# Mean squares of state space groups and latents: squares added first, then one product with ones

### What does this kernel compute?

```python
def gated_group_rms_norm(y, z, w, groups):
    g = y * jax.nn.silu(z.astype(jnp.float32))
    gg = g.reshape(shp[:-1] + (groups, shp[-1] // groups))
    gg = gg * lax.rsqrt(jnp.mean(gg * gg, axis=-1, keepdims=True) + RMS_EPS)
    return gg.reshape(shp) * w
```

```python
    q = (rms_norm_2(c_q, q_norm_w) @ uq_w).reshape(bsz, seq, MLA_N_HEADS, MLA_QK_DIM)
    kv = (rms_norm_2(c_kv, kv_norm_w) @ ukv_w).reshape(bsz, seq, MLA_N_HEADS, MLA_NOPE_DIM + MLA_V_DIM)
```

### What was edited?

For groups 0 to 6 a new step "gq" adds the second tile of squares to the first, in place, on GpSimd, and g3 is one product with on256 that waits for it. Group 7 keeps its two products. For the latents VectorE adds the tiles at the head of its part of "lt" (two sums for q, one for kv), and TensorE's part is one product with on1. The waits on the roots now use one semaphore, a_rs, in place of three.

The new step takes the empty second slot in a turn, so the other steps of a turn stay where they were. Outside of a turn there is no empty slot: the side of the weave gets one step longer, and g3 and g4 of group 6 and g4 of group 7 move relative to the projections. For group 7 the step "gq" puts nothing on any engine but is counted by the weave.

```diff
+        def summed(g):
+
+            return g < 7
...
+            slots = [("open", ("lv", k0), "ps"), ("close", ("ls", k0), [("p_lt", 1)])]
+            for k in range(k0 + 1, k1):
+                slots.append(("close", ("ls", k), [("d_lsum", k - k0)]))
...
+            "gq": lambda g: ({"g_gq": 1}, [("close", ("gs", g, 1), [("g_gq", 0)])]) if summed(g) else ({}, []),
...
-            return chain(*(emits(kind, g) for kind in ("g2", "g3", "g4")))
+            return chain(*(emits(kind, g) for kind in ("g2", "gq", "g3", "g4")))
...
-            for parts in ((tail,), (), (scan,), (scan,), (tail, scan), (scan,), (scan, tail), (scan,), (scan,), (scan,)):
+            for parts in ((tail,), (tail,), (scan,), (scan,), (tail, scan), (scan,), (scan, tail), (scan,), (scan,), (scan,)):
...
             def g3(g):
                 o_ = taken(e, "gv", g)
+                if summed(g):
+                    e.wait_ge(*on("g_gq", "gq", g))
+                    mm(o_[:, :], on256[:, :], slot("gs", g, 0)[:, :], True, True).then_inc(S("p_gv"), 1)
+                    return
                 for a in range(2):
                     e.wait_ge(*on("a_gs", "g2", g, i=a + 1))
                     mm(o_[:, :], on256[:, :], slot("gs", g, a)[:, :], a == 0, a == 1).then_inc(S("p_gv"), 1)
...
-                for k in range(k0, k1):
-                    e.wait_ge(*on("a_ls", "lq", k))
-                    mm(o_[:, :], on1[:, :], slot("ls", k)[:, :], k == k0, k == k1 - 1).then_inc(S("p_lt"), 1)
+                e.wait_ge(*on("d_lsum", "lt", k0))
+                mm(o_[:, :], on1[:, :], slot("ls", k0)[:, :], True, True).then_inc(S("p_lt"), 1)
...
             def lt(k0):
                 k1 = {0: 3, 3: 5}[k0]
+                total = slot("ls", k0)
+                for k in range(k0 + 1, k1):
+                    e.wait_ge(*on("a_ls", "lq", k))
+                    if k > k0 + 1:
+                        e.wait_ge(*on("d_lsum", "lt", k0, i=k - k0 - 1))
+                    tt(total[:, :], total[:, :], slot("ls", k)[:, :], ALU.add).then_inc(S("d_lsum"), 1)
...
+            def gq(g):
+                if not summed(g):
+                    return
+                total = slot("gs", g, 0)
+                e.wait_ge(*on("a_gs", "g2", g))
+                tt(total[:, :], total[:, :], slot("gs", g, 1)[:, :], ALU.add).then_inc(S("g_gq"), 1)
```

More of the change, by code:

```diff
@@ L773, in program @@
                               ("close", ("y", g, 1), [("d_gy", 3)]), ("open", ("gs", g, 1), "tmp")]),
-            "g3": lambda g: ({"p_gv": 2, "a_gr": 2},
+            "gq": lambda g: ({"g_gq": 1}, [("close", ("gs", g, 1), [("g_gq", 0)])]) if summed(g) else ({}, []),
+            "g3": lambda g: ({"p_gv": 1 if summed(g) else 2, "a_rs": 2},
                              [("open", ("gv", g), "ps"), ("close", ("gs", g, 0), [("p_gv", 1)]),
-                              ("close", ("gs", g, 1), [("p_gv", 2)]), ("open", ("gr", g), "tmp"),
-                              ("close", ("gv", g), [("a_gr", 1)])]),
+                              *([] if summed(g) else [("close", ("gs", g, 1), [("p_gv", 2)])]),
+                              ("open", ("gr", g), "tmp"), ("close", ("gv", g), [("a_rs", 1)])]),
             "g4": lambda g: ({"d_gn": 2, "a_yh": 2, "d_yl": 2},
@@ L1970, in order_of @@
             def order_of(sem, step):
-                return {"a_rs": 1, "a_lr": 1, "a_gr": 1}[sem]
+                return {"a_rs": 1}[sem]
             def init():
@@ L2313, in g3 @@
                 e.wait_ge(*on("p_gv", "g3", g))
-                rsqrt(buf[:, :], slot("gv", g)[:, :], EPS2, "a_gr", ("g3", g)).then_inc(S("a_gr"), 1)
+                rsqrt(buf[:, :], slot("gv", g)[:, :], EPS2, "a_rs", ("g3", g)).then_inc(S("a_rs"), 1)
             def g4(g):
@@ L2333, in lt @@
                 e.wait_ge(*on("p_lt", "lt", k0))
-                rsqrt(buf[:, :], slot("lv", k0)[:, :], EPS2, "a_lr", ("lt", k0), 1.0 / (128 * (k1 - k0))).then_inc(S("a_lr"), 1)
+                rsqrt(buf[:, :], slot("lv", k0)[:, :], EPS2, "a_rs", ("lt", k0), 1.0 / (128 * (k1 - k0))).then_inc(S("a_rs"), 1)
                 for k in range(k0, k1):
@@ L2829, in g4 @@
                 gy, rg = slot("GY", g), slot("gr", g)
-                e.wait_ge(*on("a_gr", "g3", g))
+                e.wait_ge(*on("a_rs", "g3", g))
                 for a in range(2):
@@ L2839, in lt @@
                 k1 = {0: 3, 3: 5}[k0]
+                total = slot("ls", k0)
[4 more added lines that the diff above has]
+                    tt(total[:, :], total[:, :], slot("ls", k)[:, :], ALU.add).then_inc(S("d_lsum"), 1)
                 name = "mla_q_norm_w_2" if k0 == 0 else "mla_kv_norm_w_2"
                 buf = slot("lr", k0)
-                e.wait_ge(*on("a_lr", "lt", k0))
+                e.wait_ge(*on("a_rs", "lt", k0))
                 for k in range(k0, k1):
@@ L2940, in g0 @@
                     tt(ec, ec, CTs[g % 2][:, cc].unsqueeze(1).to_broadcast([128, 4, 128]), ALU.mult).then_inc(S("g_ec"), 1)
-            play(dict(init=init, split=split, db=db, ss=ss, g0=g0))
+            def gq(g):
[4 more added lines that the diff above has]
+                tt(total[:, :], total[:, :], slot("gs", g, 1)[:, :], ALU.add).then_inc(S("g_gq"), 1)
+            play(dict(init=init, split=split, db=db, ss=ss, g0=g0, gq=gq))
         memory = memT.rearrange("(k p) t -> p k t", p=128)
```

6 lines of the change are left out of this document (2 added, 4 removed).

### What did one profiled run look like?

The page is one execution under the profiler, slowest core; times in us unless marked ns, Lnnn a source line. Parts: engine busy times, 40 slices in busy tenths (PEclk is TensorE's granted clock), DMA queues, the critical chain, the costliest instruction groups (busy, mean ns, idle before and its releaser), DMA issues.

```text
span 1725.6 us, 23302 instructions
## 1 busy us (share of the span) xinstructions
PE 1695.9 (98%) x8976; PEld 1369.7 (79%) x8976; DVE 864.3 (50%) x1769; ACT 769.7 (45%) x1319; POOL 746.3 (43%) x1001
## 2 busy tenths in 40 slices
PE   8999899999999999999999999999999999999998
PEld 8977667977988888888877777877788777787876
DVE  6498863533631212215656666166554554535445
ACT  6564743542642323214454455155444553534434
POOL 5454412422465555542445555455541433324430
PEclk9999999999999999999999999999999999999999
DMA  7423001211223232222212211221221211212201
GB/s 301 169 95 102 25 1 49 77 71 50 74 100 108 85 100 95 98 86 70 86 65 74 74 59 64 98 68 55 77 81 54 86 65 51 66 61 77 75 26 58
DMA packets 24806, 137.02 MB, mean 79 GB/s; under 512 B 2511, under 2 KB 5839, under 8 KB 11000
## 3 DMA queue, kind: packets, MB, share of 16 engines
q1 hardware_dynamic: 24696, 135.53, 23.0%
HBM read 133.40 MB, written 2.12 MB: 79 GB/s over the span
## 4 chain that ended last, share of the span: by engine, by line
PE 88%; DVE 6%; ACT 4%; issue 1%; DMA 0%; SPq 0%; DVEq 0%; ACTq 0%
PE ps L1452 84%; PE ps L1456 3%; PE ps L1460 1%; ACT whi L1958 1%; DVE LG L2400 1%; DVE tmp L2400 0%; ACT L1958 0%; ACT tmp L1958 0%; DVE XL L2475 0%; ACT XH L1958 0%; DVE XL L2471 0%; DVE mb L2403 0%; DMA MEM<-memT 0%; DVE LNS L2431 0%; DVE BL L2836 0%
## 5 line engine op out<-in xcount | busy, mean ns | idle before, releaser
L2909 POOL TENSOR_TENSOR wlo<-raw,whi 128x256 fp32r<-128x256 f32 (+1 forms) x916 | 669.9, 769 | 804.7 <-ACT whi L1958 804.5
L1958 ACT ACTIVATE whi<-raw 128x2048 fp32r<-128x2048 f32 (+4 forms) x135 | 231.5, 1718 | 192.7 <-PE ps L1452 184.7
L1452 PE MATMUL ps<-XH,whi 128*128 128x512 f32 (+1 forms) x1176 | 299.2, 375 | 4.0 <-ACT XH L1958 3.8
L1452 PE MATMUL ps<-XL,whi 128*128 128x512 f32 (+1 forms) x1176 | 281.5, 361 | 0.1
L1452 PE MATMUL ps<-XH,wlo 128*128 128x512 f32 (+1 forms) x1176 | 280.6, 360 | 0.0
L1452 PEld LDWEIGHTS ps<-XH,whi 128*128 128x128 f32 x1176 | 201.6, 190 | 43.4 <-ACT XH L1958 6.3
L1452 PEld LDWEIGHTS ps<-XL,whi 128*128 128x128 f32 x1176 | 205.1, 189 | 35.1 <-DVE XL L2475 0.3
L1452 PEld LDWEIGHTS ps<-XH,wlo 128*128 128x128 f32 x1176 | 204.7, 189 | 34.1
L2502 DVE TENSOR_TENSOR R<-ps,R 128x512 f32<-128x512 f32 (+1 forms) x112 | 73.1, 653 | 259.1 <-PE ps L1452 258.4
L1452 PE MATMUL ps<-BH,whi 128*128 128x512 f32 (+1 forms) x448 | 123.7, 395 | 0.0
L1452 PE MATMUL ps<-BL,whi 128*128 128x512 f32 (+1 forms) x448 | 118.3, 383 | 0.8 <-DVE BL L2836 0.8
(11 more groups left out here) (317 smaller groups left out, 2727.5 us busy)
## 6 DMA issues: line engine op xcount, KB each, us to landing
raw<-wall SPq DMA_DIRECT2D x107, 1024.0 KB, 4.7
raw<-wall SPq DMA_DIRECT2D x11, 512.0 KB, 3.5
raw<-wall SPq DMA_DIRECT2D x8, 576.0 KB, 3.6
raw<-wall SPq DMA_DIRECT2D x4, 768.0 KB, 4.1
BFL<-scr SPq DMA_DIRECT2D x2, 1024.0 KB, 6.8
outN<-Y SPq DMA_DIRECT2D x8, 256.0 KB, 2.1
MEM<-memT SPq DMA_DIRECT2D x2, 512.0 KB, 5.0
XTA<-x SPq DMA_DIRECT2D x2, 512.0 KB, 9.4
```

The lines of the kernel that those rows point to most:

```text
L1452: return nc.tensor.matmul(o_, l, r_, start=start, stop=stop, skip_group_check=True)
L1958: return nc.scalar.activation(o_, i_, func, bias=bias, scale=scale)
L2909: t = tt(wlo[u % NSPL][:, c], raw[u % NRAW][:, c], f32(whi[u % NSPL][:, c]), ALU.subtract)
```

### How long did it take before?

| | |
|---|---|
| median of three runs | 1727.38 us |
| span of the profiled execution | 1725.6 us |
| the execution's time around that span | not recorded; the median of the runs is 1.8 us above the span |
| TensorE products busy | 1695.9 us, 98% |
| TensorE weight loads busy | 1369.7 us, 79% |
| VectorE busy | 864.3 us, 50% |
| ScalarE busy | 769.7 us, 45% |
| GpSimd busy | 746.3 us, 43% |
| chain that ended last | PE 88%, DVE 6%, ACT 4%, issue 1% |
| granted TensorE clock, mean | 0.998 |

### What happened to the run time?

The kernel needs nearly the same time, 0.37% more.

The changed kernel takes 1734.15 us (median of 4 runs, 1733.28 to 1736.02) against 1727.16 (1725.94 to 1728.26): ratio 1.0037, 95% interval 1.0025 to 1.0049, that is +6.4 us (+4.3 to +8.5); the two medians are 7.0 apart. The forecast was 1731.7 with a range of 1725.5 to 1735.5.

A forecast was written before the change was run, and what follows sets the result against it. Two chains run side by side, TensorE's products and ScalarE's with VectorE's work, the latter ending turns 1, 2, 3 and 5. Terms 0 - 0.75 - 0.3 + 2.3 + 2.1 - 0.95 + 1.95 = +4.35 us gave 1731.7, range 1725.5 to 1735.5.

The forecast's parts named there:

- Turns 1, 2, 3 and 5: Turns scanning these groups: each saved product of 0.87 us is worth 0, since TensorE already waits at the state update.
- the other chain: ScalarE's exponentials, gates and drains with VectorE's convolutions and products, ending 0.2 us after TensorE at the state update.
- Turn 6: Turn scanning group 6: ScalarE's split ahead of the state update is 0.48 shorter, so the saved product counts -0.3 us.
- Turn 4: Turn scanning group 4: TensorE alone decides, so the saved product gives -0.75 us.
- Group 6: Group 6's own norm: new order delays BH and BL, and BL runs beside GpSimd's split; +2.3 us.
- Group 7: Group 7's norm: its scaling moves behind a residual addition on VectorE, delaying TensorE; +2.1 us.
- q: Latents of q: two products go, two VectorE sums make TensorE wait 0.79 us; net -0.95 us.
- kv: Latents of kv: one product goes, but its sum waits on VectorE behind the key's rotation; net +1.95 us.
- Rival 1: TensorE bounds throughout and moved steps are hidden: ten products saved, -8.7 us, 1718.7; chance 0.06.
- rival 3: Turns as forecast, but groups 6 and 7 cost nothing because TensorE has other work: 0, 1727.4; chance 0.12.
- rival 4: GpSimd's sums hold VectorE up 1.28 us in each of four turns: +5.1, 1736.8; chance 0.10.
- Rival 2: The four turns do get shorter, the late waits come as forecast: +0.3, 1727.7; chance 0.12.

The follow-up runs named there:

- before_both: Kernel before, weight units 67 to 88: ScalarE's high part cut to 1536 of 2048 columns, GpSimd's low pieces to 128 of 256; 1726.42 us, 0.9998.
- after_cut: Changed kernel with ScalarE's high part of weight units 67 to 88 cut to 1536 of 2048 columns; 1734.03 us, 1.0045 against the kernel before.
- g7_gap: Kernel before with only group 7's empty step gq added, no sums; 1730.50 us, 1.0019.
- turns_only: Kernel before with GpSimd sums for groups 0 to 5 only, groups 6, 7 and latents as before; 1727.35 us, 0.9999.
- order_only: Changed kernel's step order with gq empty for every group, no sums and all ones products kept; 1732.66 us, 1.0036 against the kernel before.
- sum_double: Changed kernel with a second 128x512 GpSimd addition ahead of each sum of groups 0 to 5; 1734.59 us, 1.0046 against the kernel before.

### Why was the prediction right?

The sign, the place of each loss and the range held; the median lies 2.45 us above the forecast. That the range held is in part luck: the granted clock, about 2.8 us of the measured 6.4, is missing from the sum, and the bounds that took it in had been drawn for other terms. By its steps:

- Turns 1, 2, 3 and 5 at 0: right, -0.1 together. The reason given was half right. TensorE's slack of 0.2 at the state update is shown (45.02 in before_both against 45.22). That the other chain is made of ScalarE and VectorE alone is not: shortening ScalarE's splits by 0.96 a turn gave nothing. Only with GpSimd's pieces cut too did TensorE become the bound; the prediction leaves GpSimd's split out of this chain. Whether GpSimd's cut alone would do was not tried.
- Turn 4, -0.75: -0.84. Turn 6, -0.3: -0.31, but the reason given, ScalarE's shorter split, falls with after_cut. In turn 6 GpSimd also has six pieces in place of eight, and from the start of the second split to the end of the last state update it is 17.09 us (1191.35 to 1208.44) for 17.69 in turn 2 (967.95 to 985.64); with ScalarE's part alone shortened it is 17.91 (968.26 to 986.17). So the size of this term is luck in part.
- Group 6, +2.3: +1.71 (1.31 later in the trace, after 0.40 gained ahead of it). The mis-sized part is BL beside GpSimd, +1.0 forecast and 0.66 measured (1.95 for 1.29), and BL began 0.2 earlier than forecast. The wait stood elsewhere than foretold: 1.77 at group 7's first transposes, which wait for XS, and 0.28 at the CTs product, where over 2 had been forecast.
- Group 7, +2.1: +2.08, and +2.07 in g7_gap with no other change. TensorE's wait is for BH (2.35), not for BL as forecast.
- q, -0.95: -0.87. kv, +1.95: +1.98.
- The sum of these was +4.35 and measures +3.65. What the sum did not have is the granted clock: each of three new waits of 1.8 to 2.6 us is mostly followed by a stretch at 1.2 GHz that costs 1.05 to 1.58 us, 4.2 in the profile and less in most executions: the measured +6.4 less 3.65 leaves about 2.8. The trace of before could have given the row, the wait of 2.26 at 176 us with half the clock behind it (and once 1.11 at 877), and the prediction doesn't speak of it.
- Rival 1 (1718.7) is refuted by the result and by turns_only, rival 3 by order_only and g7_gap, rival 4 by sum_double. Rival 2 is refuted by the periods.

The Trainium skill's page "Perfetto Trace Analysis" names the engine with the highest occupancy as the first to optimize (section "Identifying the Most-Contended Engine"); here TensorE was relieved of ten products, and the trace doesn't agree for four of them, which bought nothing. The Trainium skill's page "SBUF — State Buffer", section "SBUF: two separate sides", has a VectorE instruction with two inputs in SBUF and a GpSimd instruction that reads SBUF exclude each other for the whole instruction. The ESG row (0.88 to 1.29) agrees in kind. The convolution, which reads PSUM, kept its length beside the sum on GpSimd: 736 to 752 ns over all 48 of the changed kernel, 734 to 751 before.

### What carries over to other kernels?

A busy share of 98% does not make each product worth its time: look at the wait that ends the period, and at how far behind the second chain is. When a step is put into an interleaved list, its place in the list can cost more than its work; run the new order without the work. And when a change gives TensorE a new wait, add what its clock may lose behind it, by the rows of the same kernel.

### What did the runs show of the hardware?

- TensorE's granted clock fell to 0.50 behind 13 of 18 waits of 1.77 to 2.61 us, at 1.05 to 1.58 us each in the profile of the changed kernel; with products in the wait, behind none of 3 (one profile). The length of the wait isn't all: behind the 2.26 us at 176 it fell in 14 of 14 profiles, behind the 1.11 at 877 in 1 of 14, behind the 28 waits of 0.97 to 1.28 at the state updates in none, and at 827 us, behind two waits of 0.55 and 0.53, in 6 of 14. What parts these places was not tried. The scatter of single runs (1725.1 to 1731.6 for the kernel before) is of the size of a few such stretches, and those at about 180 and 827 us come where the kernels are alike.
- Shorter ScalarE instructions made the turn longer, 45.22 to 45.41 us in the kernel before and 45.25 to 45.43 in the changed one. There VectorE's products moved beside other pieces of GpSimd's split, and the last one of ESG takes 1.04 us for 0.81.
